# TensorE multiplies the identity by itself in some twenty of its waits: a two-block transformer forward pass on one core

## The diff under test

A helper `keep_busy(b, n)` puts n matmuls of the 128 x 128 float32 identity by itself into TensorE's queue, written to a part of PSUM bank b that nobody reads before it is overwritten. It is called at some twenty places, each with a fixed n, ahead of a wait of TensorE; 211 such matmuls run in one execution. In `depthwise(C - 1)` the wait for the bank is moved ahead of the others, since the matmuls write there. No other engine's program changes.

```diff
--- before.py
+++ after.py
@@ -666,6 +666,11 @@
             pe.sem_inc(rg_mm, 1)
             pe.sem_inc(f_mm, 1)
 
+            def keep_busy(b, n):
+
+                for _ in range(n):
+                    nc.tensor.matmul(ps[:, b, 0:P], ident, ident, start=True, stop=True)
+
             def out_of(u, t, n):
                 return bank(u, t, n) if n == T else two(bank(u, t))
 
@@ -798,6 +803,7 @@
                 modulation(b, (2, 3))
                 spread_roots(4, number(norm), n)
                 turn_modulation(b)
+                keep_busy(6, 11 if n > T else 5)
 
             def turn_patch(l):
 
@@ -819,6 +825,8 @@
                     sum_squares(norm, 3)
 
                 def spread_norm():
+                    if norm in (0, 4):
+                        keep_busy(6, 8 if norm == 0 else 5)
                     spread_roots(4, number(norm), T)
                 return {sums_at: last_sum, spread_at: spread_norm}
 
@@ -837,6 +845,8 @@
                                 linear(u, part(uh, n, 1), part(ul, n, 1), n, ready=u_ready(norm) if first else None,
                                        between=norm_between(norm) if first else {})
                         elif kind == "G":
+                            if u.k == K2_FFN4 + 1:
+                                keep_busy(6, 8)
                             linear(u, part(Hh, n), part(Hl, n), n, ready=h_ready(hn) if i == 0 else None)
                         else:
                             done = fi * FC + g * 8
@@ -860,7 +870,9 @@
                     return
                 if next_stage is None:
                     sums(after, False, n)
+                    keep_busy(6, 5)
                     sums(after, True, n)
+                    keep_busy(6, 3)
                     spread_roots(4, number(after), n)
                 else:
                     norm_sums(after, n, next_stage)
@@ -876,6 +888,7 @@
 
             pe.wait_ge(tok_in, 32)
             turn_tokens(xtok, 0)
+            keep_busy(6, 16)
             pe.wait_ge(ones_there, 1)
             pe.wait_ge(turned_out, 4)
 
@@ -1085,7 +1098,9 @@
                     if j >= 1:
                         sum_squares(l * 4 + 4, j - 1)
                 if l == 1:
+                    keep_busy(6, 17)
                     sum_squares(8, 3)
+                    keep_busy(6, 4)
                     spread_roots(4, 9, T)
                     turn_modulation(l)
 
@@ -1093,10 +1108,13 @@
             pe.wait_ge(tok_in, 48)
             turn_tokens(ctok, 0)
             modulation(b, (0, 1, 2, 3))
+            keep_busy(6, 5)
             sums(9, False, 512)
             sums(9, True, 512)
+            keep_busy(6, 5)
             spread_roots(4, 10, 512)
             turn_modulation(b)
+            keep_busy(6, 9)
             pe.wait_ge(turned_out, 8)
             ffn(K_SECOND, 4, 2, 512, 10, K2_CONV)
             def place_taps():
@@ -1111,12 +1129,15 @@
 
             def depthwise(j):
 
+                if j == 0:
+                    keep_busy(conv_bank(j), 5)
+                elif j == C - 1:
+                    pe.wait_ge(banks_free[0], Unit(K2_PW2).banks_free())
+                    keep_busy(conv_bank(j), 12)
                 pe.wait_ge(blocks_there, j + 1)
                 pe.wait_ge(shifted_in[j % 2], 8 * 16 * (j // 2 + 1))
                 pe.wait_ge(shifted_in_act[j % 2], 8 * 16 * (j // 2 + 1))
-                if j == C - 1:
-                    pe.wait_ge(banks_free[0], Unit(K2_PW2).banks_free())
-                elif j >= 2:
+                if 2 <= j < C - 1:
                     pe.wait_ge(cv_done, j - 1)
                 for q in range(PE_QUADS[j]):
                     for g in range(4):
@@ -1166,6 +1187,7 @@
             def z_ready(kc):
                 pe.wait_ge(z_there, kc + 1)
 
+            keep_busy(1, 31)
             for j in range(4):
                 linear(Unit(K2_PW2 + j), part(Fh, 512), part(Fl, 512), 512, ready=z_ready if j == 0 else None)
             norm_sums(11, 512, K2_FFN2)
@@ -1253,6 +1276,7 @@
                 ue = Unit(K2_WO - back)
                 pe.wait_ge(banks_free[ue.par], ue.read_out())
             scores2(0)
+            keep_busy(2, 21)
             pe.wait_ge(rot_done, 5)
             for i in range(QH + 2):
                 if i + 1 < QH:
```

## The computation

```python
def rms_norm(x, g):
    y = xf * lax.rsqrt(jnp.mean(xf * xf, axis=-1, keepdims=True) + EPS)
    return y * g
def modulate(x, g, shift, scale):
    return rmsnorm(x, g) * (1 + scale) + shift
def swiglu(h, w_in, w_out):
    gate, up = jnp.split(h @ w_in, 2, axis=-1)
    return (jax.nn.silu(gate) * up) @ w_out
# second block, i = 0 (convolution), 1 (attention)
    x = x + 0.5 * gt1 * swiglu(modulate(x, g1, sh1, sc1), ffn1_wi[i], ffn1_wo[i])
    ctx = ctx + 0.5 * cg1 * swiglu(modulate(ctx, g1, ch1, cs1), ffn1_wi[i], ffn1_wo[i])
    ...
    s_win = where(valid, q @ k_window, -inf); s_ctx = q @ k_ctx      # 16 heads, 4 kv heads
    p = softmax(concat([s_win, s_ctx, sink]))
    o = p[..., :kw] @ v_window + p[..., kw:] @ v_ctx
```

## The kernel as it stood

| what | value |
|---|---|
| time, median of 3 runs | 3189.02 us (3188.44 to 3193.09) |
| the profiled execution, its own time | 3193.47 us |
| its span | 3191.7 us |
| TensorE (PE) busy | 3107.1 us, 97% |
| VectorE (DVE) busy | 2104.6 us, 66% |
| ScalarE (ACT) busy | 1328.2 us, 42% |
| mean granted clock of TensorE | 0.985 of full |
| chain of work that ended last | PE 89%, DVE 5%, ACT 3% |

### Profiler output for the unedited kernel

How to read it: one execution, slowest core, us unless ns; L and a number is a source line. 1 busy time by engine, 2 the same in 40 slices (tenths; PEclk the granted TensorE clock), 3 DMA queues, 4 the chain that set the end, 5 groups by cost and what they waited for, 6 DMA issues and landing times.

```text
span 3191.7 us, 51097 instructions
## 1 busy us (share of the span) xinstructions
PE 3107.1 (97%) x21237; PEld 2749.3 (86%) x21237; DVE 2104.6 (66%) x3503; ACT 1328.2 (42%) x2009; POOL 2.3 (0%) x6
## 2 busy tenths in 40 slices
PE   8999999999999999999999998999999999989999
PEld 7999999999999999987888764788887888865998
DVE  6778756667677766756676496667646666464555
ACT  4455545454455554454232323422224222337444
POOL 0000000000000000000000000000000000000000
PEclk9999999999999999999999999999999999999999
DMA  7655446656655455675544454445435554340663
GB/s 203 182 172 173 153 141 178 183 186 199 183 172 174 137 161 173 177 224 140 148 134 139 134 150 128 132 132 157 134 106 147 154 148 124 113 146 1 185 185 106
DMA packets 682464, 488.00 MB, mean 153 GB/s; under 512 B 24575, under 2 KB 681337, under 8 KB 682233
## 3 DMA queue, kind: packets, MB, share of 16 engines
q1 hardware_dynamic: 677113, 480.21, 50.6%
q10 hardware_dynamic: 5120, 4.53, 0.5%
HBM read 474.57 MB, written 1.05 MB: 149 GB/s over the span
## 4 chain that ended last, share of the span: by engine, by line
PE 89%; DVE 5%; ACT 3%; DVEq 1%; DMA 1%; issue 1%; ACTq 0%; SPq 0%
PE ps L678 27%; PE ps L680 26%; PE ps L679 26%; DVE Pp L1755 1%; DVE wl L1763 1%; PE ps L1246 1%; PE ps L1225 1%; PE ps L1123 1%; ACT wh L1292 1%; DVE Hl L1755 1%; PE ps L746 1%; PE ps L1236 1%; PE ps L949 0%; PE ps L950 0%; PE ps L951 0%
## 5 line engine op out<-in xcount | busy, mean ns | idle before, releaser
L1763 DVE TENSOR_TENSOR wl<-raw,wh 128x1024 fp32r<-128x1024 f32 (+2 forms) x780 | 921.2, 1185 | 698.4 <-ACT wh L1292 696.1
L1292 ACT ACTIVATE wh<-raw 128x1024 fp32r<-128x1024 f32 (+2 forms) x780 | 794.1, 1026 | 1390.4 <-PE ps L680 1350.9
L678 PE MATMUL ps<-Fh,wh 128*128 128x256 f32 (+1 forms) x3296 | 1004.5, 305 | 14.9 <-DVE Fl L2434 8.4
L679 PE MATMUL ps<-Fl,wh 128*128 128x256 f32 (+1 forms) x3296 | 998.4, 303 | 0.0
L680 PE MATMUL ps<-Fh,wl 128*128 128x256 f32 (+1 forms) x3296 | 998.1, 303 | 0.0
L678 PE MATMUL ps<-Hh,wh 128*128 128x256 f32 (+1 forms) x2576 | 872.8, 339 | 19.9 <-DVE Hl L1755 13.9
L679 PE MATMUL ps<-Hl,wh 128*128 128x256 f32 (+1 forms) x2576 | 860.3, 334 | 0.0
L680 PE MATMUL ps<-Hh,wl 128*128 128x256 f32 (+1 forms) x2576 | 859.8, 334 | 0.0
L678 PEld LDWEIGHTS ps<-Fh,wh 128*128 128x128 f32 x3296 | 632.5, 192 | 45.1 <-issue 14.9
L680 PEld LDWEIGHTS ps<-Fh,wl 128*128 128x128 f32 x3296 | 632.6, 192 | 23.4
L679 PEld LDWEIGHTS ps<-Fl,wh 128*128 128x128 f32 x3296 | 632.8, 192 | 22.9
(11 more groups left out here) (305 smaller groups left out, 2141.7 us busy)
## 6 DMA issues: line engine op xcount, KB each, us to landing
raw<-in_ffn_w_in SPq DMA_DIRECT2D x176, 512.0 KB, 5.2
raw<-in_ffn_wi SPq DMA_DIRECT2D x176, 512.0 KB, 5.4
raw<-in_ada_w SPq DMA_DIRECT2D x144, 512.0 KB, 4.5
raw<-in_w_in SPq DMA_DIRECT2D x112, 512.0 KB, 4.7
raw<-in_ffn_w_out SPq DMA_DIRECT2D x64, 512.0 KB, 4.3
raw<-in_ffn_wo SPq DMA_DIRECT2D x64, 512.0 KB, 4.6
raw<-in_ffn_w_out SPq DMA_DIRECT2D x32, 384.0 KB, 3.8
raw<-in_ffn_wo SPq DMA_DIRECT2D x32, 384.0 KB, 3.7
```

What stands on the lines that cost most here:

```text
L678: nc.tensor.matmul(o, wh[:, u.par, kc, w], xh(kc), start=(kc == 0), stop=False)
L679: nc.tensor.matmul(o, wh[:, u.par, kc, w], xl(kc), start=False, stop=False)
L1292: nc.scalar.activation(tile_of(wh[:, u.par], t, n), tile_of(raw[:, u.slot], t, n), ACT.Copy) \
L1763: V.tensor_tensor(tile_of(wl[:, u.par], t, n), tile_of(raw[:, u.slot], t, n), tile_of(wh[:, u.par], t, n).bitcast(F32), ALU.subtract).then ...
```

## Timing with the edit

About level: a run takes 0.29% less time than it did.

The changed kernel took 3179.34 us (median of 6 runs, 3177.99 to 3181.76) against 3188.73 us before (6 runs, 3184.77 to 3193.09): the ratio is 0.9971, with a 95% interval of 0.9961 to 0.9981. It is faster by 9.4 us, 0.29%. The profiled pair differs by more, 3191.7 - 3176.8 = 14.9 us of span, because the profiled execution of before was the slowest of its kernel; the runs of before spread over 8 us, those of after over 4. Against the median of 22 runs of before that stand beside the experiments, 3187.17 us, the gain is 7.8 us.

What follows compares the result with a forecast made beforehand. TensorE was taken to bound the kernel, 97% busy. The gains summed to 13 us, less 1 for products that outlast their wait, giving 3177 us, 8 in 10 between 3169 and 3186.

Steps and rivals of the forecast that it cites:

- the passage between the blocks: Block one to two, 1420 to 1440 us: 5.2 us lost, part idle; with the next norm's spreading, 2 us to win.
- the attention: 2860 to 2880 us: 8.6 us lost, softmax of first heads holds TensorE until 2872.5; at most 4.8 us, 3 expected.
- The main cause is the clock, and only where TensorE sets the pace: Whole kernel: only the low clock after waits can be won, where TensorE sets the pace; 48 us of full-speed time ungranted.
- The products as fillers that cost little: 211 inserted products at about 0.24 us, 51 us in all, nearly all inside waits; 1 us deducted for outlasting them.
- Nothing after the four 512-token norms: After these norms TensorE starts at low clock but still waits 0.82 us for VectorE's wl; gain 0.
- Start: 0 to 40 us: 6.8 us lost to low clock, TensorE waits eat half and busy VectorE some; 3.5 us to win.
- Last depthwise step: 1960 to 1980 us: 3.4 us lost to low clock, 2 us to win.
- Single drops and the last transposes: Single clock drops near 732 and 2993 us and the last transposes: 2.5 us to win together.

## Afterwards

### Why the prediction was right, and where it was off

The forecast was 3177 us, 12 us faster, between 3169 and 3186 us. The kernel took 3179.34 us, 9.4 us faster. That the sum came out near is in part luck: the passage between the blocks was priced 1.9 us too low and the attention 1.7 us too high.

**The main cause is the clock, and only where TensorE sets the pace.** In the profiled pair TensorE ran at 1.2 GHz instead of 2.4 in 14 stretches after waits before, 97 us in all; with the change in 2, 18 us. With each inserted product cut from 128 columns to 8, same places and about the same length at equal clock, the mean granted clock was 0.984 instead of 0.997 and the kernel took 3201.0 us, 11 us above before by the ratio of the runs, since the fillers at half clock outlast their waits. In the first 50 us the clock fell with the 8-column products as before, and nothing was won; the full-width products won 3.0 us. The Trainium skill (TensorE: Matmul & The Clock Gate, "The HAM clock gate (the 'warmup' mystery)") calls the throttled state the default that activity releases; the traces agree, with 0.985 without the inserted products and 0.997 with them.

**The products as fillers that cost little: right in the main.** The forecast priced one at 0.24 us and 211 at 51 us, nearly all inside waits. One took 0.245 us (eleven in 2.70), and TensorE was busy 26.5 us more in a shorter span. The attention's 21 outlasted their wait by 1.6 us, but the scores behind them, run at full clock, still ended in time for the softmax. The twelve of the last depthwise step, 2.94 us, made it 2.1 us longer than in a kernel that has none there and kept its clock.

**Nothing after the four 512-token norms: right, and part of where the clock's gift went.** In the profiled pair 38 us of full-speed time came back and 14.9 us of span. VectorE makes `Hl` for eight tiles with pauses of at most 0.2 us and then, after ScalarE, the next unit's `wl`, for which TensorE waits 0.8 us whatever its clock. From the spreading product of the norm at 2420 us to the second unit after it 18.39 us pass in the kernel before, 18.39 in the changed one and 18.39 with these products left out. With the inserted products after the four norms and those ahead of the convolution's second product alone, the kernel took 3187.4 us, against 3187.2 before (22 runs); with all others and not these, 3180.9 us. By the traces the clock gave back 10.2 us in these five places and the kernel won none of it; 10.2 in the passage between the blocks, of which it won 3.9; 6.8 at the start, 3.0 won; 5.1 in the attention, 1.3 won.

**Start, 3.5 us forecast: 3.0 by the traces.** The first unit no longer ran at half clock; the waits for squares (0.53 and 1.60 us) kept their length.

**Passage between the blocks, 2 us forecast: under-sized.** The traces give 3.9 us. At half clock the spreading product took 1.97 us, the transposes of the context 3.65 and the next norm's spreading product 2.07; with the change 1.10, 1.94 and 1.16. That is 3.5 us, and it counts: VectorE waits for both spreading products and ScalarE for the transposes. The forecast took 5.2 us lost there, called part of it idle and gave 2, the next norm's spreading included; but in the 10.2 us at half clock TensorE stood still for only about 2. These three before, and then with the change:

```profile
1431.79 1.97 PE L746 MATMUL ps<-Rr,co 128*128 128x64 f32 x8 [1.02 <-DVE Rr L1773]
...
1434.37 3.65 PE L873 MATMUL ps<-co,QK 128*128 128x128 f32 x16
...
1446.64 2.07 PE L746 MATMUL ps<-Rr,co 128*128 128x128 f32 x8 [1.48 <-DVE Rr L1773]
```

```profile
1427.10 1.10 PE L751 MATMUL ps<-Rr,co 128*128 128x64 f32 x8
...
1428.46 1.94 PE L885 MATMUL ps<-co,QK 128*128 128x128 f32 x16
...
1439.18 1.16 PE L751 MATMUL ps<-Rr,co 128*128 128x128 f32 x8 [0.16 <-DVE Rr L1797]
```

**Last depthwise step, 2 us forecast: open in size.** Its products took 5.36 us instead of 7.48, which is 2.1 us, and the profiled pair shows 4.7 us in all. But a kernel without inserted products there ran them in 5.35 us too, in the execution profiled. What it brings on the average of executions was not measured.

**Attention, 3 us expected, 4.8 at most: the step that was over-sized.** It brought 1.3 us. The 21 products held the clock through the first wait, but not through the next, 0.38 and 1.80 us long, for the softmax of the first head: TensorE then ran 10.2 us at half clock. The forecast had named this drop and weighed it too lightly. Seven more products in that wait kept the clock full, the attention's start got 3.7 us shorter again, and the kernel took 3175.2 us. Together that is 5.0 us, a little over the bound of 4.8 that the forecast had set because the softmax of the first heads would hold TensorE.

**Single drops and the last transposes, 2.5 us forecast.** The drops near 735 and 2995 us gave 1.6 and 1.3 us. The last transposes gave nothing: 16 records took 4.92 us before and after, at low clock both times.

The profiled pair alone would have said 14.9 us. Where the clock falls seems to differ between executions: the depthwise step without inserted products took 5.35 us in one execution and 7.48 in another, of two kernels that differ elsewhere and in the order of two waits there, and whose medians are the same. The Trainium skill (same page and section) says of a kernel's first matmuls that the number of slow ones varies from run to run; that is of the start, and the step here lies in the middle.

### What to carry to other kernels

A low clock costs time only where another engine, or the end of the kernel, waits for TensorE: before filling a wait, look whether the first unit behind it ends in another wait, and for whom. Fill with full-width products, priced from a row and about as long as the wait, and fill the next wait of the same pipeline as well, since one left open takes back what the first saved. Compare several executions before crediting a stretch: here one pair of traces overstated the gain by more than half.

### What the hardware did that had not been expected

- An 8-column float32 product behind its own 128x128 weight load occupied TensorE about as long as a 128-column one (2.85 and 2.94 us for twelve at full clock), but kept the clock up in few places: the mean was 0.984 against 0.997, though near 733 and 2993 us, after five such products, it stayed full.
- Short waits were enough to lose the clock: 1.80 us after one of 0.38 in the attention, 2.57 us ahead of a norm's first unit. One of 2.0 us, for the values' `wl` behind a dense unit, did not lose it, nor did one of 2.56 us ahead of a norm's first unit (at 2037 us of the kernel that had every inserted product but those of the five places).
- In the attention a low clock stayed low under load. In the kernel before it was low for 20.5 us, though TensorE was busy for 18.0 of the 21 us shown here; the same products kept a full clock full where the wait ahead of them was filled.

```profile
2862.00:2883.00 21.00, 18.02 (x34) 7.99 (x35) 11.68 (x33) 8.03 (x21) 0.00 (x0) 0.52 0.11 38
```
